# Delta rule and merge of an encoder step: filler ahead of one wait, an earlier store, rounded row sums, semaphore clears inside the stages

## The diff under test

- Of each tile, TensorE issues its run of 156 gate products ahead of the wait for VectorE's second `at` result, not behind it.
- In prompt tiles ScalarE issues the store of the packed blocks one weight split sooner.
- The two row sums, products with a matrix of ones in plain float32, become two accumulated fp32r products each, with a rounded high part and a low part of the gates and of beta. VectorE makes four masked products for them, not two, and two small copies.
- The buffers of the block solve lie elsewhere. Its sizes stay (blocks of 16, three levels above them).
- The blocks that clear semaphores are gone. GpSimd clears the early ones at the end of the mixer's list and the rest during the merge; those of stage `d` are not cleared.
- The merge's first half unit takes all high products first, then the low weights, then the low inputs; VectorE, not ScalarE, rounds its weight and a quarter of its input.

TensorE in a delta tile:

```diff
-                w(dd["trig"], tot(2, 1))
+                if t == 0:
+                    pe.wait_ge(ones_set, 1)
+                w(dd["trig"], tot(4, 2))
                 for g in range(2):
-                    pe.matmul(ps[1][:, g * 512:(g + 1) * 512], ones, at(SLOT[3] + g * 512, 512), start=True, stop=True).then_inc(dd["rows"], 1)
+                    out = ps[1][:, g * 512:(g + 1) * 512]
+                    pe.matmul(out, ones_r, at_r(SLOT[3] + g * 512, 512), start=True, stop=False)
+                    pe.matmul(out, ones_r, at_r(SLOT[5] + g * 512, 512), start=False, stop=True).then_inc(dd["rows"], 1)
...
-                w(dd["trig"], tot(2, 2))
+                w(dd["trig"], tot(4, 4))
                 w(dd["ediff"], tot(1, 1))
                 for g in range(2):
-                    pe.matmul(ps[1][:, g * 512:(g + 1) * 512], ones, at(SLOT[8] + g * 512, 512), start=True, stop=True).then_inc(dd["rows"], 1)
+                    out = ps[1][:, g * 512:(g + 1) * 512]
+                    pe.matmul(out, ones_r, at_r(SLOT[8] + g * 512, 512), start=True, stop=False)
+                    pe.matmul(out, ones_r, at_r(SLOT[9] + g * 512, 512), start=False, stop=True).then_inc(dd["rows"], 1)
...
+                gates(156 if streams else 156)
                 w(dd["at"], tot(2, 2))
-                gates(156)
```

ScalarE in a prompt tile, and VectorE at the start of a tile:

```diff
                     eexp()
                     s(0, 1)
                     hi(3)
+                    tri_out()
                     hi(4)
-                    tri_out()
                     tri_in()
...
-                v.tensor_tensor(eb, bm(tri), bc(gcur), ALU.mult).then_inc(dd["trig"], 1)
-                v.tensor_tensor(xb, bm(ident), bc(bcur), ALU.mult).then_inc(dd["trig"], 1)
+                hi16, lo16 = (beta_r[:, i, :] for i in range(2))
+                lk(v.tensor_copy(hi16, smalld[:, 0:16]))
+                lk(v.tensor_tensor(lo16, smalld[:, 0:16], hi16.bitcast(F32), ALU.subtract))
+                for mat, i, o, slot in ((tri, 0, 0, 3), (tri, 1, 0, 5), (ident, 0, 8, 8), (ident, 1, 8, 9)):
+                    v.tensor_tensor(at_r(SLOT[slot], H, P), bm(mat), bc(beta_r[:, i, o:o + 8].bitcast(F32)), ALU.mult).then_inc(dd["trig"], 1)
                 w(dd["gsum"], tot(1, 1))
                 G, toend = smalld[:, 16:24], smalld[:, 24:32]
```

The clears:

```diff
                 low(n)
+            for s in early_sems:
+                pool.sem_clear(s)
 
         mixer.close()
+        early_marks.close()
...
-                clear_semaphores(self.sems)
                 self.mem.close()
 
...
-        clear_semaphores(first_sems)
...
+            for s in first_sems:
+                pool.sem_clear(s)
             pool.wait_ge(half_mm, MH)
```

The merge's first half unit on TensorE, ScalarE, VectorE and GpSimd:

```diff
-            merge_half(0, 0, 0, 1, o_lo)
+            h3, l3 = (wlo[:, 0, i * HW:(i + 1) * HW].rearrange("p (k c) -> p k c", c=P) for i in range(2))
+            pe.wait_ge(mw_hi, 1)
+            for k in range(8):
+                if k == 2:
+                    pe.wait_ge(o_hi_second, 1)
+                elif k % 2 == 0:
+                    pe.wait_ge(o_hi, max(1, k // 2))
+                for o, c in TCOLS:
+                    pe.matmul(ps[1][:, o:o + HT], h3[:, k, :], ohi[:, k, c], start=k == 0, stop=False)
+            pe.wait_ge(mw_lo, 1)
+            for k in range(8):
+                for o, c in TCOLS:
+                    pe.matmul(ps[1][:, o:o + HT], l3[:, k, :], ohi[:, k, c], start=False, stop=False)
+            for k in range(8):
+                if k % 2 == 0:
+                    pe.wait_ge(o_lo, k // 2 + 1)
+                for o, c in TCOLS:
+                    ins = pe.matmul(ps[1][:, o:o + HT], h3[:, k, :], olo[:, k, c], start=False, stop=k == 7)
+            ins.then_inc(half_mm, 1)
             merge_half(1, 1, 1, 1)
...
             split(ohi, of, 0, o_hi)
-            merge_weight(0, 0, None)
-            split(ohi, of, 1, o_hi)
             split(ohi, of, 2, o_hi)
-            merge_weight(1, 1, None)
             act.wait_ge(gate_st, 16 * 2 * KD)
             split(ohi, of, 3, o_hi)
+            act.wait_ge(mw_hi, 1)
+            merge_weight(1, 1, None)
...
+            v.tensor_copy(wlo[:, 0, 0:HW], mraw[0]).then_inc(mw_hi, 1)
+            v.tensor_copy(ohi[:, 2:4, :], of[:, 2:4, :]).then_inc(o_hi_second, 1)
...
-            with pool.Fori(0, MN) as n:
+            pool.wait_ge(mw_hi, 1)
+            pool.tensor_tensor(wlo[:, 0, HW:2 * HW], mraw[0], wlo[:, 0, 0:HW].bitcast(F32), ALU.subtract).then_inc(mw_lo, 1)
+            pool.wait_ge(o_lo, 4)
+            pool.wait_ge(mw_hi, 2)
+            pool.tensor_tensor(wlo[:, 1, HW:2 * HW], mraw[1], wlo[:, 1, 0:HW].bitcast(F32), ALU.subtract).then_inc(mw_lo, 1)
+            with pool.Fori(1, MN) as n:
                 for j in range(2):
                     st.count(pool, "pool", mw_hi, n * 2 + (j + 1))
                     pool.tensor_tensor(wlo[:, j, HW:2 * HW], mraw[j], wlo[:, j, 0:HW].bitcast(F32), ALU.subtract).then_inc(mw_lo, 1)
```

More of the change, by code:

```diff
@@ L21 @@
 PT = NP_TOK // P
+TB, TOP_LEVELS = 16, 3
 KD = D // P
@@ L99, in build, with early @@
             ("x1_spill", (P, TILES * D)), ("xg_spill", (P, GT, D)), ("gates_dram", (CHUNKS, P, TD // GTOK, ET * GTOK)),
[L100 to L103, removed]
+            ("tri_dram", (H, P, TB)), ("inv_dram", (2 * H, P, TB)), ("tri_dram_s", (H, P, NT)), ("inv_dram_s", (2 * H, P, NT)))}
+        gates_T, qkv_dram, conv_dram, x1_spill, xg_spill, gates_dram, tri_dram, inv_dram, tri_dram_s, inv_dram_s = (
+            dram[n] for n in ("gates_T", "qkv_dram", "conv_dram", "x1_spill", "xg_spill", "gates_dram", "tri_dram", "inv_dram", "tri_dram_s", "inv_dram_s"))
+        first_sems, early_sems = [], []
+        first_marks, early_marks = ctx.enter_context(ExitStack()), ctx.enter_context(ExitStack())
+        def early(name):
+            early_sems.append(early_marks.enter_context(nc.semaphore(name)))
+            return early_sems[-1]
         def sem(name):
-            first_sems.append(first.enter_context(nc.semaphore(name)))
+            first_sems.append(first_marks.enter_context(nc.semaphore(name)))
             return first_sems[-1]
@@ L131, in build, with at_r @@
             ohi, clo, olo, chi = (later.enter_context(nc.sbuf_tensor(n, [P, 8, T], F32R)) for n in ("ohi", "clo", "olo", "chi"))
+        with ExitStack() as later:
+            rounded = later.enter_context(nc.sbuf_tensor("rounded", [P, 49152], F32R))
+        def at_r(off, *dims):
+            v = rounded[:, off:off + dims[0] * (dims[1] if len(dims) > 1 else 1)]
+            return v.rearrange("p (a b) -> p a b", a=dims[0]) if len(dims) > 1 else v
+        ones_r, beta_r = at_r(4736, P), at_r(4864, 2, 16)
         KEEP = 20480
@@ L176, in build @@
         xin = at(VT, TILES, D)
-        ld_par, ld_pre, ld_x = sem("ld_par"), sem("ld_pre"), [sem(f"ld_x{t}") for t in range(TILES)]
+        ld_par, ld_pre, ld_x = early("ld_par"), early("ld_pre"), [early(f"ld_x{t}") for t in range(TILES)]
         pace = {e: sem(f"pace_{e}") for e in ("sp", "act", "pe", "dve", "pool")}
@@ L182, in build @@
         msq, rsq, root, xscaled, xtr, xevac, x_hi, x_lo = (
-            sem(n) for n in ("msq", "rsq", "root", "xscaled", "xtr", "xevac", "x_hi", "x_lo"))
-        ba_mm, ba_act, ba_dve = sem("ba_mm"), sem("ba_act"), sem("ba_dve")
+            early(n) for n in ("msq", "rsq", "root", "xscaled", "xtr", "xevac", "x_hi", "x_lo"))
+        ba_mm, ba_act, ba_dve = early("ba_mm"), early("ba_act"), early("ba_dve")
         a_link, d_link = sem("a_link"), sem("d_link")
@@ L237, in build @@
         evac["gate"] = sem("evac_gate")
[L238 to L241, removed]
+        conv_done = {kd: early(f"conv_done_{kd}") for kd in "qkv"}
+        silu_done = {kd: early(f"silu_done_{kd}") for kd in "qkv"}
+        stage_done = {kd: early(f"stage_done_{kd}") for kd in "qkv"}
+        prefix_done = {kd: early(f"prefix_done_{kd}") for kd in "qkv"}
         prefix_done["c"], cstate_out = (ctx.enter_context(nc.semaphore(n)) for n in ("prefix_done_c", "cstate_out"))
[L243 to L249, removed]
+        sq_done = {kd: early(f"sq_done_{kd}") for kd in "qk"}
+        mm_sum = {kd: early(f"mm_sum_{kd}") for kd in "qk"}
+        norm_root = {kd: early(f"norm_root_{kd}") for kd in "qk"}
+        norm_inv = {kd: early(f"norm_inv_{kd}") for kd in "qk"}
+        norm_done = {kd: early(f"norm_done_{kd}") for kd in "qk"}
+        qkv_st = {kd: early(f"qkv_st_{kd}") for kd in "qkv"}
+        glu_done, cconv_done, cconv_out = early("glu_done"), early("cconv_done"), early("cconv_out")
         dve_loop = sem("dve_loop")
@@ L290, in build, with solving @@
         tri_st, tri_ld, inv_st, inv_ld = (sem(n) for n in ("tri_st", "tri_ld", "inv_st", "inv_ld"))
[L291 to L297, removed]
+        TOP = LEVELS - TOP_LEVELS
+        PER_ATL, PER_X, PER_TX, PER_T, PER_TT = 2 * TOP_LEVELS, 2 * TOP_LEVELS, 4 * TOP_LEVELS - 2, 2 * TOP_LEVELS, 2 * TOP_LEVELS + 2
+        assert 2 ** TOP == TB
+        def solving(streams):
+            b = NT if streams else TB
```

(59 more changed lines are left out.)

## The program it belongs to

```python
def gated_delta_chunked(q, k, v, beta, g, s0, chunk):
    ...
    G = jnp.cumsum(g, axis=-1)
    ...
    decay = jnp.exp(jnp.where(causal, G[..., :, None] - G[..., None, :], -jnp.inf))
    kk = jnp.einsum('bnhid,bnhjd->bnhij', k, k)
    a_mat = jnp.where(strict, beta[..., :, None] * kk * decay, 0.0) + jnp.eye(chunk, dtype=jnp.float32)
    ...
    sol = lax.linalg.triangular_solve(a_mat, rhs, left_side=True, lower=True)
...
    y_conv = c @ conv_pw2
...
    y_dn = o.reshape(bsz, t_len, DN_VAL).astype(xn.dtype) @ dn_w_o
    g_conv, g_dn = jnp.split(jax.nn.sigmoid(gates), 2, axis=-1)
    out = (g_conv * y_conv + g_dn * y_dn) @ w_out
```

## Baseline

| what | before |
|---|---|
| median of 3 runs (lowest to highest) | 4455.91 us (4454.51 to 4465.52) |
| the profiled execution: time, span | 4456.63 us, 4455.0 us |
| TensorE matmul busy | 4325.3 us, 97% of the span |
| VectorE, ScalarE, GpSimd busy | 3421.6, 1322.9, 1415.8 us |
| gate products of L495, idle time before them put down to VectorE's L1348 | 8.7 us over five tiles |
| VectorE, idle ahead of L1336 in the prompt tile that starts near 1122 us | 6.01 us |
| that tile: TensorE's L613 ends, VectorE's L1348 ends | 1146.73 us, 1148.74 us |

### One profiled run, no edit

The page is one execution under the profiler, slowest core; times in us unless marked ns, Lnnn a source line. Parts: engine busy times, 40 slices in busy tenths (PEclk is TensorE's granted clock), DMA queues, the critical chain, the costliest instruction groups (busy, mean ns, idle before and its releaser), DMA issues.

```text
span 4455.0 us, 64966 instructions
## 1 busy us (share of the span) xinstructions
PE 4325.3 (97%) x25301; PEld 4034.0 (91%) x25301; DVE 3421.6 (77%) x4293; ACT 1322.9 (30%) x1746; POOL 1415.8 (32%) x872
## 2 busy tenths in 40 slices
PE   8999999999999999999889999999999999999997
PEld 8999999999998998899888989999989989989984
DVE  5788995444434330278978999999999999999998
ACT  4333333222222221322552232232222222222222
POOL 0010113222222333233433343343343343343332
PEclk8999999999999999999999999999999999999998
DMA  3222223222234342311489999999999999999998
GB/s 123 85 86 88 89 87 115 88 88 85 81 120 175 123 173 85 142 67 67 134 295 382 388 396 391 392 396 392 389 397 392 388 398 391 390 386 393 390 385 326
DMA packets 270777, 1086.53 MB, mean 244 GB/s; under 512 B 38256, under 2 KB 87728, under 8 KB 197040
## 3 DMA queue, kind: packets, MB, share of 16 engines
q0 software_dynamic: 74752, 538.99, 30.9%
q1 hardware_dynamic: 139824, 399.73, 25.2%
q10 hardware_dynamic: 55936, 144.00, 8.5%
HBM read 1016.77 MB, written 65.86 MB: 243 GB/s over the span
## 4 chain that ended last, share of the span: by engine, by line
PE 44%; DVE 2%; DMA 2%; issue 1%; ACT 1%; SPq 0%; POOL 0%; DVEq 0%; ACTq 0%
PE ps L2680 14%; PE ps L2716 7%; PE ps L2717 7%; PE ps L2718 7%; PE ps L2683 7%; DMA work<-in_peer_u,sel 1%; PE ps L2667 1%; DMA work<-in_peer_v,sel 1%; ACT work L2767 0%; DVE work L3005 0%; DMA keep<-in_u_units 0%; DVE keep L3025 0%; ACT work L2736 0%; DVE workr L2983 0%; SPq L2619 0%
## 5 line engine op out<-in xcount | busy, mean ns | idle before, releaser
L495 PE MATMUL ps<-xhi,hi 128*128 128x320 f32 x2560 | 771.2, 315 | 18.1 <-DVE arena L1348 8.7
L495 PE MATMUL ps<-xlo,hi 128*128 128x320 f32 x2560 | 760.7, 310 | 0.0
L2680 PE MATMUL ps<-xlo,whi 128*128 128x384 f32 x1984 | 665.7, 336 | 0.0
L2680 PE MATMUL ps<-xhi,whi 128*128 128x384 f32 x1984 | 664.5, 335 | 0.0
L3115 POOL DMA_INDIRECT work<-in_peer_u,sel x256 | 430.3, 1681 | 647.2 <-DVE hid L3005 621.3
L2716 PE MATMUL ps<-vhi,ahi 128*128 128x512 f32 x1488 | 588.5, 396 | 22.5 <-DVE workr L2983 22.1
L3115 POOL DMA_INDIRECT work<-in_peer_v,sel x256 | 393.0, 1535 | 675.2 <-DVE keep L3025 667.9
L3025 DVE SCALAR_TENSOR_TENSOR keep<-work,act_w,keep 128x2048 f32<-128x2048 f32 x256 | 600.1, 2344 | 8.7 <-DMA work<-in_peer_v,sel 8.1
L3005 DVE CUSTOM_DVE_ANT_0 work<-work,keep 128x2048 f32<-128x2048 f32 x256 | 584.6, 2285 | 20.1 <-DMA work<-in_peer_u,sel 19.1
L2717 PE MATMUL ps<-workr,ahi 128*128 128x512 f32 x1488 | 588.2, 395 | 0.0
L2718 PE MATMUL ps<-vhi,alo 128*128 128x512 f32 x1308 | 516.2, 395 | 0.0
(11 more groups left out here) (376 smaller groups left out, 7642.8 us busy)
## 6 DMA issues: line engine op xcount, KB each, us to landing
work<-in_v_units ACTq DMA_DIRECT2D x256, 512.0 KB, 7.9
keep<-in_w_first SPq DMA_DIRECT2D x160, 512.0 KB, 3.6
work<-in_u_units SPq DMA_DIRECT2D x120, 512.0 KB, 8.0
wraw<-in_u_units SPq DMA_DIRECT2D x120, 512.0 KB, 7.8
keep<-in_w_units SPq DMA_DIRECT2D x32, 1024.0 KB, 4.9
gates_dram<-work SPq DMA_DIRECT2D x8, 3072.0 KB, 11.6
gbuf<-gates_dram SPq DMA_DIRECT2D x30, 768.0 KB, 10.8
arena<-in_w_units SPq DMA_DIRECT2D x32, 512.0 KB, 3.9
```

The lines of the kernel that those rows point to most:

```text
L495: m = pe.matmul(out[:, o:o + HT], w[:, k, :], x[:, 8 * kh + k, c], start=kh == 0 and i == 0, stop=kh == 1 and i == 23)
L2680: pe.matmul(out, h3[:, k, :], (xlo if m % 2 else xhi)[:, 8 * half + k, :], start=half == 0 and m == 0, stop=False)
```

## A guess before measuring

TensorE was taken to set the time, VectorE's added work costing only where TensorE waits. Row sums minus 8.5, moved wait net minus 2, first border minus 8 and second minus 1.5 made minus 20: 4436 us, range 4427 to 4447.

## Timing with the edit

Faster: a run takes 0.5% less time than it did.

The kernel takes 4436.27 us after the change (median of 5 runs, 4427.35 to 4441.77) and 4455.91 us before (5 runs, 4453.32 to 4465.52). The ratio is 0.995 with a 95% interval of 0.9937 to 0.9963, so 16 to 28 us are gained and 19.6 in the medians. The profiled execution, 4441.77 us with a span of 4440.2, was the slowest of the five. This matters: behind the second border, in code that no kernel here changes, the profiled executions of the eight kernels took 2278.7 to 2291.0 us, and the changed kernel's was the longest.

The account below looks back on a forecast made before the run.

Parts of the forecast that it names:

- row sums: Ten plain float32 groups over five deltas, 1.96 us each, become rounded products of about 0.95 us: minus 8.5 us.
- the wait behind filler: TensorE's wait put behind gate products: 8.7 us gone, 4 given back in prompt tiles, 2.5 in stream tile; net minus 2.
- the first stage border: Without clears and with high products first, TensorE's stand of 7.4 us and two of about 1 us shrink: minus 8.
- The second border: TensorE's time at the second stage border: minus 1.5 us, called an estimate.
- a microsecond taken off its own list is a microsecond off the end: In the mixer TensorE has filler for nearly every delta-rule wait, so time off its list shortens the kernel equally.
- the give-back: TensorE reaches the block solve's result sooner while VectorE gets more work: 4 us in prompt tiles, 2.5 in the stream tile.
- the earlier store shortens the solve's wait on its load: In prompt tiles, the earlier store shortens the block solve's wait on its load, which is 6.70 us in the stream tile.
- The stream tile: Here VectorE's added work was to delay TensorE, giving back 2.5 us of the gain.

## Review

### Why the sum was right, and its parts were not

The forecast was 4436 us from four terms: row sums minus 8.5, the wait behind filler net minus 2, the first stage border minus 8, the second minus 1.5. The kernel took 4436.27. That the sum fits is luck: by the traces the four prompt tiles and the stream tile gave 8.2 us where 10.5 were forecast, the first border 10.3 where 8 were, and the two misses cancel.

**The main cause is the first border between the stages.** From the last gate product of the delta rule to the second half unit of the merge TensorE needed 21.68 us before and 11.38 after, 10.3 of the 19.6 us. With the old order put back alone the stretch took 17.87 us, with the clear blocks put back alone 14.44: 6.5 us belong to the order and 3.1 to the clears, and 0.7 only to both. The forecast had the mechanism, shorter gap and high products first, and gave it 8. The old half unit ran at a granted clock of 0.56 behind its gap of 7.4 us and the new one at 1.00; but the clock is not what the new one gains by. With the clears back, and in four kernels that keep the new border, it ran at 0.81 to 0.83 and took the same 8.6 us, because in the new order the splits of its inputs set its time. How much of the old order's cost is the clock's and how much its waits' is open.

**The second border** was given 1.5 us and gave 1.46; with the clear blocks put back alone it took 1.6 us more.

**The row sums' term** was the work on TensorE's list: two groups a tile at 0.85 us. They measured 0.76 in the stream tile (1.80 to 1.04 us) and 0.79 in a prompt tile (1.72 to 0.93), so about 7.8 over ten groups. The 8.5 doesn't follow from the two times given for it, 1.96 us for a plain group and 0.95 for a rounded one, which differ by 1.01; the plain group takes 1.80 us from its start to that of the next products, and with that the difference is 0.85. The step "a microsecond taken off its own list is a microsecond off the end" failed: with the plain float32 sums put back alone the four prompt tiles took only 1.4 us more, because about half of each tile's saving was then waited for (TensorE's wait for the low weight halves that GpSimd makes is 4.0 us there and 7.4 in the changed kernel) and because one tile of the changed kernel lost 1.6 us to a lower clock.

**The wait behind filler**, the one for VectorE that 156 gate products now go ahead of, was given a net 2 us, as 8.7 gone and 6.5 given back. In the traces 8.7 us are gone, and 6.8 came up as a wait for GpSimd and 1.8 in the stream tile: about nothing in sum. Yet with the wait put back alone the kernel took 4445.17 us, 8.9 more: with the shorter row sums that wait is 2.83 us long and not 2.06, and the clock was 0.93 in the 25 us behind it in every prompt tile. So the two parts are not a sum. Row sums with the wait in place leave a usual tile at 118.90 us (before 118.92), filler with the old row sums at 117.4, and both together 116.67.

**Where the give-back comes from** was named wrongly: not the block solve's result but the filler itself. Its next weight is split by ScalarE behind the solve's store in ScalarE's own list, and TensorE stood about 1.8 us a tile for the low half. With that split moved ahead of the solve's load this wait vanished, and one of 1.15 us for the solve's result came up.

**The step that failed outright** is "the earlier store shortens the solve's wait on its load". VectorE's wait for that load, 3.25 to 3.79 us in each prompt tile, is gone after the change, but with the store alone in its old order it is gone as well. In the stream tile, where the store's place is as it was, the wait is 6.68 us after 6.70. In the prompt tiles the moved wait of TensorE took it away: before, ScalarE's split ahead of the store stood for a gate product behind TensorE's wait, and the store left 35.04 us into the tile. With the gate products first it left after 31.20 us, and after 31.19 with the old order: it then waits for VectorE's blocks either way. Put ahead of a weight split that was ready sooner, it delayed that split by 0.9 us and the solve by 1.0. With the store put back alone the tiles took 458.1 us and not 463.6, of which 1.6 us are the changed kernel's tile with the lower clock, and the kernel took 4424.70 us. Beside the moved wait this part of the change is a loss, and the sum hides it.

**The stream tile** was to lose 2.5 us to VectorE's delay against 2.2 saved (the row sums' 1.7 and a wait of 0.5). It lost 1.8 in a new wait for VectorE's copies (one of 0.17 us stood 2.11 us beside GpSimd's subtraction, into which the two products more had moved it; with the plain row sums put back alone this wait is gone) and 0.8 in a longer wait for ScalarE, and is even, 166.65 to 166.28 us. Four kernels with the same stream tile took 166.9 to 167.0 us, at a clock of 0.89 and not 0.94 in 30 us of it, so it gained nothing.

### What to carry to other kernels

Filler helps only as far as its own inputs are free of the wait that it fills: follow the filler's producers through each engine's list, where a DMA issue that waits holds everything behind it. An instruction moved forward in such a list to where its input isn't ready yet only delays its neighbour. And parts that lengthen and shorten the same wait are costed together, since shortening the list ahead of a wait alone can give nothing.

### What the runs showed of the hardware

- A VectorE product on 128x8 elements takes 0.16 us alone and took 2.11 when it started 0.33 us behind a GpSimd subtraction on 128x1024; it ended 0.02 us behind GpSimd's end, with the early store and with the store put back. A copy of the same size did so too in the stream tile, 2.11 us where it takes 0.17, up to 0.03 us behind GpSimd's end. The Trainium skill, SBUF — State Buffer, section "Who interferes with whom", says that a VectorE instruction with two inputs in SBUF contends with a GpSimd instruction that reads SBUF, and that whoever comes second waits for the whole instruction; the product has both inputs there, and the trace agrees.
- Short stands of TensorE can be followed by a lower clock. Behind a stand of 2.83 us it was 0.93 over 25 us in all four prompt tiles of one kernel, and behind one of 2.79 us at the border 0.81 to 0.83 over 8.6 us in four of five kernels. Behind stands of about 1.8 to 2.1 us it was 1.00 in twelve of sixteen tiles; in the other four, of three kernels, it was 0.89 over 15 us, and these tiles took about 1.6 us more. What picks the tile is open.
